# Thirty-two-column matmuls in the recurrence and the attention, and cached keys and values loaded earlier

## The edit

In the recurrence levels 0 to 5 are computed only where keys and queries lie in the same 32 keys (16 queries): per chunk four matmuls of 32 key columns, into a compact tile `near` of 16 columns, spread into a zeroed `att` ahead of level 6. The output matmuls, the scores of group 1 (in halves) and the weighing of groups 0 and 1 are cut along the output's partitions into parts of 32 (64). Behind the last attention step the low halves of weights go from GpSimd to VectorE, ScalarE takes its weights and gates ahead of the sample's parts, and the split of `o_a` moves from the end phase to the last attention slot. The cached keys and values get other columns of `row_hi` (the place of `h_hi`): two chunks of keys and nine blocks of values go where only groups 1 and 2 read, and are loaded once group 2's last keys are done.

```diff
...
 att = past_c[0][:, 0:2 * P].rearrange("p (c t) -> p c t", c=4)
+near = past_c[0][:, 2 * P:2 * P + CH // 8].rearrange("p (c t) -> p c t", c=4)
+NEAR_LEVELS, STRETCHES = 6, [(slice(32 * j, 32 * j + 32), slice(16 * j, 16 * j + 16)) for j in range(4)]
+near_level, near_diag = sb("near_level", [P, NEAR_LEVELS, 16], U32), sb("near_diag", [P, 16])
...
 l_ps = [x[:, 0:2 * P].rearrange("p (c t) -> p c t", c=4) for x in l_banks]
+near_ps = [x[:, 0:CH // 8].rearrange("p (c t) -> p c t", c=4) for x in l_banks]
...
-wide_level = lambda n, l: not sample(n) and l >= 6
+near_level_of = lambda n, l: not sample(n) and l < NEAR_LEVELS
+wide_level = lambda n, l: not sample(n) and l >= NEAR_LEVELS
...
     w, m = chunk(n), chunk_q(n)
+    if near_level_of(n, l):
+        for c in range(4):
+            for keys_at, queries_at in STRETCHES:
+                x = (x_sb[l % 2] if l else keys(n))[:, c * P + keys_at.start:c * P + keys_at.stop]
+                y = x[:, 1::2] if l else q_of(n)[:, c * m + queries_at.start:c * m + queries_at.stop]
+                mm = pe.matmul(near_ps[l % 2][keys_at, c, :], x, y, start=True, stop=True, skip_group_check=True)
+        mm.then_inc(s["l_done"], 1)
+        return
...
+OUT_PARTS = [slice(32 * a, 32 * a + 32) for a in range(4)]
...
     for c in range(4):
-        o = o_ps[:, c * m:(c + 1) * m]
-        pe.matmul(o, v_in[n % 2][0:w, c, :], att[0:w, c, 0:m], start=True, stop=False)
-        mm = pe.matmul(o, s0[:, c, :] if sample(n) else state_of(n, c), q_in[:, c * m:(c + 1) * m], start=False, stop=True)
+        before_chunk = s0[:, c, :] if sample(n) else state_of(n, c)
+        for out_at in OUT_PARTS:
+            pe.matmul(o_ps[out_at, c * m:(c + 1) * m], v_in[n % 2][0:w, c, out_at], att[0:w, c, 0:m], start=True, stop=False,
+                      skip_group_check=True)
+        for out_at in OUT_PARTS:
+            mm = pe.matmul(o_ps[out_at, c * m:(c + 1) * m], before_chunk[:, out_at], q_in[:, c * m:(c + 1) * m], start=False, stop=True,
+                           skip_group_check=True)
...
     w, m = chunk(n), chunk_q(n)
+    if near_level_of(n, l):
+        src = near_ps[l % 2]
+        if l == 0:
+            dve.tensor_tensor(near, src, near_diag[:, :].unsqueeze(1).broadcast_to([P, 4, 16]), ALU.mult).then_inc(s["pred_done"], 1)
+        else:
+            dve.wait_ge(s["pred_done"], 8 * n + l)
+            dve.sem_inc(s["seen"], 1)
+            dve.copy_predicated(near, near_level[:, l:l + 1, :].broadcast_to([P, 4, 16]), src).then_inc(s["pred_done"], 1)
+        return
...
         dve.wait_ge(s["pred_done"], 8 * n + l)
+        if l == NEAR_LEVELS:
+            wait(dve, s["o_done"], n)
+            for keys_at, queries_at in STRETCHES:
+                dve.tensor_copy(att[keys_at, :, queries_at], near[keys_at, :, :])
...
             past_scan(dve, n + 2)
+    dve.memset(att, 0.0)
...
             dve.wait_ge(const_in, 96)
+            for keys_at, queries_at in STRETCHES:
+                dve.tensor_copy(near_level[keys_at, :, :], level[keys_at, 0:NEAR_LEVELS, queries_at])
+                last = dve.tensor_copy(near_diag[keys_at, :], diag[keys_at, queries_at])
+            last.then_inc(s["near_set"], 1)
+            dve.wait_ge(s["near_set"], 1)
...
-k_sb = [row_hi[:, 0:PAIRS, c * CH:min((c + 1) * CH, KEYS * P)] for c in range(4)]
-dec_v = lambda m: row_hi[:, PAIRS + m // 3, m % 3 * CH:(m % 3 + 1) * CH] if m < KEYS - 1 else row_lo[:, 0, 0:CH]
+SOON = KEY0[0] // 2
+K_COLS = [slice(0, CH), slice(EACH, EACH + CH), slice(CH, 2 * CH), slice(EACH + CH, EACH + CH + P)]
+k_sb = [row_hi[:, 0:PAIRS, cols] for cols in K_COLS]
+def dec_v(m):
+    if m < 8:
+        return row_hi[:, PAIRS + m // 2, m % 2 * EACH:m % 2 * EACH + CH]
+    return row_hi[:, PAIRS + m - 8, CH:2 * CH] if m < KEYS - 1 else row_lo[:, 0, 0:CH]
...
+GROUP_2_DONE = stage_ready(len(STAGES) - 2)
+SOON_FILL = next(T for T in range(STEPS) if begins[T + 1] >= 8 * GROUP_2_DONE)
...
         elif g == 1:
-            mm = pe.matmul(s_ps[h][:, 0:2 * P], qT[1][part, i:NW:2], kT[1][part, i:CH:2], start=True, stop=True)
+            for u, half in HALVES:
+                mm = pe.matmul(s_ps[h][half, 0:2 * P], qT[1][part, i + 2 * half.start:i + 2 * half.stop:2][:, 0:P // 2], kT[1][part, i:CH:2],
+                               start=True, stop=True, skip_group_check=True)
...
                                probsT[:, 2 * h + a, W * q:W * q + W], v_sb[2][:, r, h, :], start=True, stop=True, skip_group_check=True)
-        elif g == 1:
-            for b in range(nb):
-                mm = pe.matmul(o_ps(T)[:, h * (HD + 1):(h + 1) * (HD + 1)], probsT[:, nb * h + b, :], v_sb[1][:, 2 * i + b, h, :],
-                               start=(b == 0), stop=(b == nb - 1))
...
             for b in range(nb):
-                for u, half in HALVES:
-                    mm = pe.matmul(o_ps(T)[half, h * (HD + 1):(h + 1) * (HD + 1)], probsT[:, nb * h + b, half], v_sb[0][:, 2 * i + u + b, h, :],
+                for a in range(4):
+                    part = slice(W * a, W * (a + 1))
+                    block = 2 * i + b if g == 1 else 2 * i + a // 2 + b
+                    mm = pe.matmul(o_ps(T)[part, h * (HD + 1):(h + 1) * (HD + 1)], probsT[:, nb * h + b, part], v_sb[g][:, block, h, :],
...
     pe.wait_ge(s["sample_copy_done"], r + 1)
...
 t["o_b_split"] = [(s["o_hi_done"], 1), (s["o_lo_done"], 1)]
+t["o_a_split"] = [(s["o_a_hi_done"], 1), (s["o_a_lo_done"], 1)]
...
             act.copy(t["o_hi"][1], t["o_b"][:, :, :]).then_inc(s["o_hi_done"], 1)
+        if T >= STEPS:
+            scalar_events(act, T)
+        if T == LAST - 1:
+            wait_stored(act, t["o_a_done"])
+            act.copy(t["o_hi"][0], t["o_a"][:, :, :]).then_inc(s["o_a_hi_done"], 1)
...
             weights_of_groups(act, n)
-        if T >= STEPS:
-            scalar_events(act, T)
...
             largest(dve, T)
+        if T >= STEPS:
+            late_weights_low(dve, T)
...
             compare_groups(dve, n)
+        if T == LAST - 1:
+            dve.wait_ge(s["o_a_hi_done"], 1)
+            dve.tensor_tensor(t["o_lo"][0][:, :, :], t["o_a"][:, :, :], t["o_hi"][0].bitcast(F32), ALU.subtract) \
+               .then_inc(s["o_a_lo_done"], 1)
+    dve.wait_ge(s["w_lo_done"], TILES + 2 - W_SLOTS)
+    weights_low(dve, TILES + 2)
...
     for kind, x in events(T):
+        if kind == "weights" and T < STEPS:
+            weights_low(pool, x)
+def late_weights_low(dve, T):
+    for kind, x in events(T):
         if kind == "weights":
-            weights_low(pool, x)
+            wait(dve, s["w_lo_done"], x - W_SLOTS)
+            weights_low(dve, x)
...
             sample_queries(pool)
-    weights_low(pool, TILES + 2)
...
 def load_sample_keys(sp, c):
-    sp.wait_ge(s["unit_done"], KEYS_DONE)
+    sp.wait_ge(s["unit_done"], GROUP_2_DONE if c < 2 else KEYS_DONE)
...
     loaded = s["sample_values_loaded"]
+    if part < 6:
+        sp.wait_ge(s["unit_done"], KEYS_DONE if part == 5 else GROUP_2_DONE)
     if part < 4:
-        sp.dma_start(row_hi[:, PAIRS + part, 0:3 * CH], dr["v_c"][:, 3 * part:3 * part + 3, :].rearrange("p b c -> p (b c)")).then_inc(loaded, 16)
-        return
-    sp.dma_start(dec_v(KEYS - 1), dr["v_c"][:, KEYS - 1, :]).then_inc(loaded, 16)
-    for n, g in enumerate(ORDER):
-        sp.dma_start(v_new[g * ST:(g + 1) * ST, :].rearrange("t (j c) -> t j c", c=P),
-                     dr["v_s"].rearrange("(j g) t c -> g t j c", g=G)[n]).then_inc(loaded, 16)
+        odd, pair = part % 2, part // 2
+        sp.dma_start(row_hi[:, PAIRS + 2 * pair:PAIRS + 2 * pair + 2, odd * EACH:odd * EACH + CH],
+                     dr["v_c"][:, 4 * pair + odd:4 * pair + odd + 3:2, :]).then_inc(loaded, 16)
+    elif part == 4:
+        sp.dma_start(dec_v(KEYS - 1), dr["v_c"][:, KEYS - 1, :]).then_inc(loaded, 16)
+    elif part == 5:
+        sp.dma_start(row_hi[:, PAIRS:2 * PAIRS, CH:2 * CH], dr["v_c"][:, 8:12, :]).then_inc(loaded, 16)
+    else:
+        for n, g in enumerate(ORDER):
+            sp.dma_start(v_new[g * ST:(g + 1) * ST, :].rearrange("t (j c) -> t j c", c=P),
+                         dr["v_s"].rearrange("(j g) t c -> g t j c", g=G)[n]).then_inc(loaded, 16)
+KEY_PARTS_AT = {SOON_FILL: (0,), SOON_FILL + 1: (1,), STEPS - 2: (2,), STEPS - 1: (3,)}
+VALUE_PARTS_AT = {SOON_FILL + 1: (0,), SOON_FILL + 2: (1, 2), SOON_FILL + 3: (3, 4), STEPS - 1: (5,), STEPS: (6,)}
...
             tiles_of_sync(sp, T)
-        for n in at_step(T, stored_at):
-            load_rows(sp, n)
+        if T < STEPS:
+            for n in at_step(T, stored_at):
+                load_rows(sp, n)
...
                     load_stage(sp, n + 2)
-        if T == LAST_FILL:
-            load_sample_keys(sp, 0)
...
             load_sample_tables(sp)
-            load_sample_keys(sp, 1)
-            load_sample_keys(sp, 2)
-        if T == STEPS - 1:
-            load_sample_keys(sp, 3)
-            load_sample_values(sp, 0)
-        if STEPS <= T < STEPS + 4:
```

(42 more changed lines are left out.)

## What the kernel has to compute

```python
h = rmsnorm(x, norm_gain) * (1 + scale) + shift
qa, ka, va, za, qb, fb, ib, zb, ga, gb = split(h @ w_in)
# branch A: 3 groups x 8 heads x 64, (window, dilation) = (128, 1), (512, 4), (2048, 16)
s = einsum(q, k) * ATTN_SCALE - slopes * dist        # 129 keys of each query; q, k are RMS-normed
o_g = einsum(exp(s - m), v) / l                      # prompt: 2048 rows; sample: 8 x 8 rows over the cache
o_a = einsum(softmax(lse over groups), o_g) * silu(za)
# branch B: HGRN2, 4 heads, 128 x 128 state, f = lb + (1 - lb) * sigmoid(fb)
att[t, s] = sum_f q[t, f] * k[s, f] * exp(b[t, f] - b[s, f])   # s <= t, b the running sum of log f
o_b = rmsnorm(att @ i + (q * exp(b)) @ state) * silu(zb)
merged = sigmoid(ga) * (o_a @ w_branch_a) + sigmoid(gb) * (o_b @ w_branch_b)
y = x + gate * (merged @ w_out)
```

## Baseline

| what | value |
|---|---|
| time before, median of 3 (lowest, highest) | 827.49 us (827.49, 829.22) |
| profiled execution: its time, its span | 830.85 us, 829.1 us |
| span of the cores | 818.8 to 829.1 us |
| TensorE busy | 737.7 us (89%) |
| VectorE, ScalarE, GpSimd busy | 330.0, 368.3, 269.2 us |
| 325 to 450 us: TensorE, VectorE busy | 118.41, 79.44 us |
| 690 to 720, 720 to 740 us: TensorE busy | 22.91, 13.42 us |
| 740 to 770, 770 to 800 us: TensorE busy | 25.90, 25.57 us |
| granted clock 690, 720, 740, 770 us on | 0.93, 0.84, 0.84, 0.89 |
| DMA share 690, 720, 740, 770 us on | 0.64, 0.92, 0.60, 0.90 |
| low half of a weight tile on GpSimd (L2040) | 2389 ns, 36 of them |

### One profiled run, no edit

One profiled execution on the slowest core, in us unless ns is written; L12 is line 12 of the kernel. 1 busy time (PEld: TensorE's weight loads), 2 busy tenths in 40 slices (PEclk: granted clock), 3 DMA queues, 4 the chain that ended last, 5 costly groups with the idle time before them and its releaser, 6 DMA issues. The chain is left out here.

```text
span 829.1 us, 13675 instructions; the slowest of 8 cores (818.8 to 829.1 us)
## 1 busy us (share of the span) xinstructions
PE 737.7 (89%) x5315; PEld 670.4 (81%) x5315; DVE 330.0 (40%) x738; ACT 368.3 (44%) x738; POOL 269.2 (32%) x176
## 2 busy tenths in 40 slices
PE   0578899999999899998999989999989899768898
PEld 0257778799999899998999979979879798557898
DVE  0348667001011344377676212333343534412474
ACT  1336655311113545444435335656656564423551
POOL 0304541310114522355346112233323234315433
PEclk9999999999999899999999979999999999879899
DMA  8944431471245756624232137365454744895781
GB/s 250 281 140 136 141 108 63 151 255 57 67 128 165 229 160 186 186 80 124 61 107 74 53 96 205 74 154 146 143 156 108 189 123 136 218 293 164 236 283 53
DMA packets 101432, 123.85 MB, mean 149 GB/s; under 512 B 26984, under 2 KB 76456, under 8 KB 101112
## 3 DMA queue, kind: packets, MB, share of 16 engines
q1 hardware_dynamic: 100792, 122.84, 50.5%
q10 hardware_dynamic: 576, 0.14, 0.1%
HBM read 98.47 MB, written 24.48 MB: 148 GB/s over the span
## 5 line engine op out<-in xcount | busy, mean ns | idle before, releaser
L1599 PE MATMUL attention_u<-h_hi,w_hi 128*128 128x264 f32 (+3 forms) x416 | 132.9, 319 | 19.0 <-POOL w_lo L2040 16.3
L2040 POOL TENSOR_TENSOR w_lo<-w_raw,w_hi 128x1024 fp32r<-128x1024 f32 x36 | 85.8, 2389 | 187.0 <-ACT w_hi L1768 187.0
L1600 PE MATMUL attention_u<-h_lo,w_hi 128*128 128x264 f32 (+3 forms) x416 | 126.5, 304 | 0.0
L1601 PE MATMUL attention_u<-h_hi,w_lo 128*128 128x264 f32 (+3 forms) x416 | 126.4, 304 | 0.0
L1599 PEld LDWEIGHTS attention_u<-h_hi,w_hi 128*128 128x128 f32 x416 | 81.5, 196 | 32.8 <-issue 25.6
L850 PE MATMUL hgrn_u<-h_hi,w_hi 128*128 128x344 f32 (+3 forms) x288 | 96.8, 336 | 0.0
L852 PE MATMUL hgrn_u<-h_hi,w_lo 128*128 128x344 f32 (+3 forms) x288 | 89.0, 309 | 0.0
L851 PE MATMUL hgrn_u<-h_lo,w_hi 128*128 128x344 f32 (+3 forms) x288 | 89.0, 309 | 0.0
L1600 PEld LDWEIGHTS attention_u<-h_lo,w_hi 128*128 128x128 f32 x416 | 81.7, 196 | 0.0
L1601 PEld LDWEIGHTS attention_u<-h_hi,w_lo 128*128 128x128 f32 x416 | 81.5, 196 | 0.0
L573 POOL TENSOR_TENSOR w_lo<-w_raw,w_hi 128x1024 fp32r<-128x1024 f32 x15 | 36.0, 2398 | 119.0 <-ACT w_hi L500 119.0
(11 more groups left out here) (264 smaller groups left out, 1564.5 us busy)
## 6 DMA issues: line engine op xcount, KB each, us to landing
w_raw<-in_w_qkv SPq DMA_DIRECT2D x36, 512.0 KB, 4.8
project_x<-in_xT SPq DMA_DIRECT2D x8, 1032.0 KB, 8.5
project_before_h<-in_w_ada SPq DMA_DIRECT2D x4, 2048.0 KB, 18.1
w_raw<-in_w_g SPq DMA_DIRECT2D x16, 512.0 KB, 4.9
w_raw<-in_w_b SPq DMA_DIRECT2D x12, 512.0 KB, 4.3
scratch_i_rows<-project_parts SPq DMA_DIRECT2D x16, 256.0 KB, 3.7
project_w_gate<-in_w_ada SPq DMA_DIRECT2D x2, 2048.0 KB, 10.9
hgrn_past_v<-scratch_i_rows SPq DMA_DIRECT2D x16, 256.0 KB, 3.3
```

The lines of the kernel that those rows point to most:

```text
L1599: pe.matmul(to, w_hi[b][:, k, :], h_hi[:, k, c], start=(k == 0), stop=False)
L1600: pe.matmul(to, w_hi[b][:, k, :], h_lo[:, k, c], start=False, stop=False)
L1601: mm = pe.matmul(to, w_lo[b][:, k, :], h_hi[:, k, c], start=False, stop=(k == KD - 1))
L2040: pool.tensor_tensor(w_lo[b][:, :, :], w_raw[b][:, :, :], w_hi[b][:, :, :].bitcast(F32), ALU.subtract).then_inc(s["w_lo_done"], 1)
```

## Timing with the edit

New time over old: 0.9755, so faster.

The changed kernel takes 808.99 us (median of four; lowest 807.04) against 827.49 us. One of the four took 865.69 us, with the cores of one die at a lower granted clock, and the ratio leaves such executions out: 0.9755 (95% interval 0.973 to 0.978), or 20.3 us less. That is inside the stated range, 3 to 5 us above the forecast of 804.

A forecast was written before the change was run, and what follows sets the result against it. The prediction took TensorE to bound nearly the whole kernel. It added 12 us from cut matmuls and 12 us from late low halves, split, loads and clock to 24 us less, predicting 804 us, 789 to 818 in 8 cases of 10.

The forecast's parts named there:

- TensorE bounds the recurrence: Recurrence: TensorE, bounding nearly the whole kernel (busy 737.7 of 829.1 us), does short matmuls between always-ready projection tiles.
- its shorter level copies: Recurrence: VectorE is busy two thirds of the time and its level copies get shorter; part of keeping 12 us.
- Levels 6 us, outputs 6 us less: Recurrence: cutting six levels saves 4 to 9 us, likeliest 6; cutting 64 output records goes from 12 us to about 6.
- I keep 12 us of 15: Recurrence and attention: of 15 us less TensorE work from levels, outputs and weighing, 12 us shorten the kernel.
- Attention 3 us: Attention: cutting group 1's weighing saves 64 x 0.045 = 3 us of TensorE, group 0's nearly nothing.
- 6 us for low halves, 2 for the split, 4 for the loads and the clock: Late, behind 690 us: VectorE's low halves win 6 us, the earlier split 2, earlier loads and a kept-up clock 4.
- The clock did stay up: Late stretch: fewer waits should keep the granted clock up, 0.84 from 720 us; 4 us together with earlier loads.
- The split of the attention's output: Late: TensorE's 3.6 us wait for this split shrinks as it moves ahead of the last weights; 2 us.
- The strongest way to the other side: VectorE stalls, early loads delay rows and weights, small matmuls lower the clock: gains lost, near 831 us; slower 0.05.

## Looking back

### Why the prediction was right, and which terms were off

**The cause.** Most of the 20.3 us come from two places. In the late part, between the last score and the first branch product, the stretch shrank from 59.7 to 48.3 us, because two limits that stood at about the same time were both moved: the low halves of the last weights (made on VectorE in 1.2 us instead of 2.4 us on GpSimd, with ScalarE taking weights first) and the cached values (loaded into columns that are free once group 2's keys are done). With the low halves and ScalarE's order put back alone the kernel took 0.9887 of the time before instead of 0.9755, with the places and times of the loads put back alone 0.9887 as well. In the recurrence the stretch shrank from 141.1 to 132.9 us, because matmuls cut into 32-column parts take less of TensorE, which bounds it; part of this is a higher granted clock.

**"TensorE bounds the recurrence": right.** With the level products and the outputs whole again the recurrence took 141.6 us, and the kernel 0.9855 of the time before instead of 0.9755. That run also put VectorE's copies back, but VectorE was 3 us busier in the changed recurrence (85.6 against 82.6), so its shorter level copies (a table of 16 columns instead of 64, but four spreading copies a step) did not bring the gain, as the forecast had half assumed.

**"Levels 6 us, outputs 6 us less": the sum nearly came out, the terms did not.** The distance between the projection matmuls on both sides gives a product's price; the projection matmul ahead has 0.16 us of it, the pace of such matmuls. A level product then took from 357.46 + 0.16 to 358.43 us before, and from 358.79 + 0.16 to 359.40 us after (timeline of TensorE, core 3, before and then after):

```profile
357.46 0.32 PE L852 MATMUL hgrn_u<-h_hi,w_lo 128*128 128x344 f32 x1
357.62 1.00 PE L1046 MATMUL hgrn_l<-hgrn_past_f 128*128 128x64 f32 x8
358.43 0.41 PE L850 MATMUL hgrn_u<-h_hi,w_hi 128*128 128x344 f32 x1
```

```profile
358.79 0.31 PE L857 MATMUL hgrn_u<-h_hi,w_lo 128*128 128x344 f32 x1
359.03 0.45 PE L1046 MATMUL hgrn_l<-hgrn_past_f 128*32 128x16 f32 x32
359.40 0.42 PE L855 MATMUL hgrn_u<-h_hi,w_hi 128*128 128x344 f32 x1
```

That is 0.81 against 0.45 us, and the median of the 16 and 14 such products on this core that did not wait is 0.81 against 0.46. The difference of 0.36 us for each of 24 products makes 8.6 us, inside the 4 to 9 of the forecast. The output block of a head took from 373.63 + 0.15 to 375.49 us before and from 373.95 + 0.15 to 375.23 us after, 1.71 against 1.13 us, 0.58 us for each of 4 heads or 2.3 us:

```profile
373.63 0.31 PE L852 MATMUL hgrn_u<-h_hi,w_lo 128*128 128x328 f32 x1
373.78 0.33 PE L1077 MATMUL hgrn_o_and_ss<-hgrn_past_c,hgrn_past_v 128*128 128x64 f32 x2
...
375.49 0.40 PE L850 MATMUL hgrn_u<-h_hi,w_hi 128*128 128x328 f32 x1
```

```profile
373.95 0.31 PE L857 MATMUL hgrn_u<-h_hi,w_lo 128*128 128x328 f32 x1
374.20 0.32 PE L1095 MATMUL hgrn_o_and_ss<-hgrn_past_c,hgrn_past_v 128*32 128x64 f32 x8
...
375.23 0.42 PE L855 MATMUL hgrn_u<-h_hi,w_hi 128*128 128x328 f32 x1
```

The forecast took the part's price for the levels from a form with 32-column parts that uses only two of the four column groups (0.027 us a record; the four-group form took 0.014), and for the outputs it took a row's busy time as TensorE's cost. Rows overlap: the outputs' rows added up to 12.1 us before, where the four blocks took 4 x 1.71 = 6.8 us, and 4 x 1.13 = 4.5 us after. The Trainium skill, page "TensorEngine Tiling (Array Packing)", section "Key Properties", says that different tiles can work in parallel and that a change of tiling mode drains TensorE. The trace fits both: a record adds half as much busy time with four column groups as with two, and a cut group starts 0.08 us late (at 359.03, where the matmul before would have let it start at 358.95).

**"I keep 12 us of 15": near in sum, with a larger loss to waits than it says.** These 12 us stand for the recurrence and the attention, which were 8.2 and 3.5 us shorter. In the recurrence TensorE's busy time fell by 13.4 us, but it idled 14.4 instead of 9.3 us: 3.6 us of the 5.1 are waits before level products whose scaled queries VectorE had not made, 8.6 us in the changed recurrence against 5.0 (waits of TensorE there, core 3, before and then after):

```profile
PE hgrn_l L1046 <- DVE hgrn_past_f L1217: 3.1, 4, 1.0
PE hgrn_l L1039 <- DVE hgrn_past_f L1217: 1.9, 2, 1.0
```

```profile
PE hgrn_l L1046 <- DVE hgrn_past_f L1238: 6.0, 6, 1.4
PE hgrn_l L1053 <- DVE hgrn_past_f L1238: 2.6, 2, 1.3
...
PE hgrn_o_and_ss L1095 <- DVE hgrn_past_c L1260: 0.6, 1, 0.6
```

The rest is the wait of 0.6 us before the outputs, 0.6 us more for GpSimd and 0.2 us that no row names. A quicker TensorE waits more for the chain that feeds it.

Not all of the 8.2 us is work that went away, either. One core of the kernel before held a granted clock of 0.997 in the recurrence and took 139.6 us with 130.2 us of TensorE busy, where core 3, at 0.987, took 141.1 with 131.8; all eight of the changed kernel were at 0.994 to 1.000 and took 132.8 to 133.1. By that one core the gain at equal clock is 6.8 us. The higher clock goes with the cut, though why is not shown: in six profiled executions with the cut recurrence 47 of 48 cores had 0.99 or more there, in the two with whole matmuls 5 of 16 did, the others 0.976 to 0.988.

**"Attention 3 us" (the weighing of group 1): sized too high; its part of the time is not decided.** The stretch was 3.5 us shorter, but the same cut code took 210.8 us in one execution and 214.9 in another, with the granted clock at 0.97 to 0.99 and at 0.97 to 0.98 on most cores. With the attention's matmuls whole the time was 0.979 of before, with an interval that holds the 0.9755 of the changed kernel. TensorE's busy time in the stretch, on cores of one clock (0.984 to 0.987), was 201.1 us with whole matmuls and 199.9 us with cut ones (means of four and five cores): the cut of the weighing and of group 1's scores saves about 1.1 us of TensorE, and that the stretch gets shorter by it is not shown.

**"6 us for low halves, 2 for the split, 4 for the loads and the clock": the total was right (12 against 11.4), the division into terms failed.** The forecast added them as independent gains. Low halves and loads are two limits in a row. In the kernel before TensorE met them one after the other, and the one hid the other: it waited 11.6 us (mean of the cores) for low halves in that stretch, and reached the product with the cached values 43.2 us behind the last score. It waited there for 0.4 to 1.6 us on four cores and not at all on the other four (waits of TensorE, core 3, before):

```profile
PE attention_u L1599 <- POOL w_lo L2040: 9.6, 3, 4.5
PE attention_ss L1689 <- DMA sample_hi<-in_kT_c: 3.7, 2, 3.5
PE attention_t_rest L1716 <- issue: 1.6, 1, 1.6
```

On all eight cores the last load of values had been sent only 2.9 to 5.1 us before that product, so quicker low halves alone could not have brought it forward by much. With the low halves put back to GpSimd and ScalarE's order restored, this product starts at 42.5 us and the stretch takes 58.8 us: the early loads alone win 1 us. With the loads put back, TensorE waits 9.1 to 11.2 us (means of the cores, with SyncE's order of before and with the new one) for the values instead, the product starts at 42.1 to 45.8 us and the stretch takes 58.4 to 61.9 us: the quick low halves alone win 1 us or nothing. With both, the product starts at 31.8 us. Either half was worth about 10 us given the other, and next to nothing without it.

The step that missed is thus to add the two as terms of their own, 6 us and a part of 4. That the DMA engines are busy there is right, but it is only a part of what holds up the loads: with the loads and the queue of before SyncE stood 9.0 us before a load of rows that must wait for the stores of the sums, the stores took 10.2 us to land with the DMA engines fully busy (share 1.01), and only then could it send the last values. The last of them was sent at 735.3 us and the product began at 742.95 us; how much of these 7.6 us was other traffic was not tried.

The clock did stay up, as the forecast said: the median of the late stretch was 0.93 instead of 0.88, and 0.83 and 0.87 in the two runs with the loads put back. Of the 11 us that the mean core won there, 8.4 are idle time and 2.6 are busy time. The split of the attention's output, 2 us in the forecast, won nothing that can be seen: its wait fell from 3.6 to 1.4 us, but the wait for the gates at the same place rose from 1.5 to 3.7 us (means of the cores), and the stretch of the branch products took 31.7 us before and after.

**The strongest way to the other side** did not come. It was that VectorE stalls under its extra low halves, that the early loads delay rows and weights, and that many small matmuls lower the clock. TensorE waited 1.0 us (mean of the cores) for low halves that VectorE made in the late stretch, that stretch got shorter, and the recurrence kept a clock of 0.99 to 1.00 with its many small matmuls.

**Forecast and time.** The forecast was 24 us, and the executions were 20.3 us quicker. In the two profiled ones the median core gained 24.2 us and the slowest 22.9, but the one of the kernel before was itself 3.4 us above its median. That 24.2 meets the forecast so closely is in part luck: it holds 1.1 us from ahead of the recurrence, which no term named, and 3.5 us of attention, of which the cut is not shown to be the cause.

### What to carry to other kernels

Where an engine waits at a place, look for what else lands at that place at about the same time: removing one limit of such a pair wins next to nothing (here 1 us of 11), and an experiment that takes back either half seems to lose the whole gain, so such terms must not be added. Price small matmuls by the distance between the large ones around them in the timeline, not by the busy time of their row, and take the price from a form that uses as many column groups as the new one. Loads that depend on nothing late may belong ahead of those that wait, in a queue that one engine issues in order: here that was done together with new places for the data, worth 10 us in all, while the order alone behind the last attention step, with the early loads in place, was worth about 1 us. Compare TensorE's busy time between cores of the same granted clock: that showed 1.1 us in the attention where the lengths of the stretch scatter by 4 us and more.

### What the runs showed of the hardware

Cutting a 128-column f32 matmul with few moving columns into four 32-column parts on different output partitions made the group quicker although it has four times the records. In the level products 8 records took 0.81 us; 32 records, each with a quarter of the keys and a quarter of the queries, took 0.37 us and a pause of 0.08 us before them. For the outputs, where the parts do the same arithmetic, 16 records took 1.71 us and 64 took 1.03 us behind a pause of 0.10 us.

With the core's DMA engines fully busy (share 1.01) two stores took 10.2 us to land that took 1.6 to 3.2 us earlier in the same execution.

The length of the attention stretch goes with the granted clock from core to core of the changed kernel's execution: 210.0 to 210.8 us on the five cores at 0.98 to 0.99, 213.2 to 214.3 us on the three at 0.97 to 0.98. In another kernel with the same attention code seven of eight cores took 212.9 to 217.6 us. Differences of under 4 us between two executions of that stretch do not show by themselves that the code is the cause. The recurrence of the changed kernel, at 0.99 to 1.00, took 132.8 to 133.1 us on all eight.
